# Retention chunks: per-head scores from 64 rows, per-head state products from 64 stationary columns

### Which function is being tuned?

```python
def step(s, inp):
    qb, kb, vb = inp
    scores = jnp.einsum('bhik,bhjk->bhij', qb, kb) * decay
    o = jnp.einsum('bhij,bhjv->bhiv', scores, vb) + jnp.einsum('bhik,bhkv->bhiv', qb * q_dec, s)
    s = s * c_dec + jnp.einsum('bhjk,bhjv->bhkv', kb * k_dec, vb)
    return s, o
```

### What was edited?

Scores: instead of one product over 128 rows and 256 masked columns into one bank, each head has a product over its own 64 rows and its 128 columns; head 0 goes to bank 4, head 1 to bank 5. The banks no longer alternate, so `a_ret` waits until VectorE has read the scores of the chunk before. State: instead of one product with 128 stationary and 256 moving columns, each head has one with 64 stationary columns and its own 128 moving columns, written to its half of the partitions in the same 128 columns of bank 6. VectorE updates the state of both heads in one operation and reads the scores from two banks.

```diff
         def a_ret(u, c):
...
             else:
                 pe.wait_ge(*sg.after("vg_ready", (u, c - 1)))
+                pe.wait_ge(*sg.after("awork", (u, c - 1)))
...
-            nc.tensor.transpose(ps[:, a, 0:128], pt[:, 1, s], ident)
+            nc.tensor.transpose(ps[:, 4, 0:128], pt[:, 1, s], ident)
             pe.wait_ge(*sg.after("qd_ready", (u, c)))
-            mm(ps[:, a, 128:384], pt[:, 1, s], qd(c), start=True, stop=True).then_inc(*sg.on("a_done", (u, c)))
+            for h in range(2):
+                q = slice(64 * h, 64 * h + 64)
+                ins = mm(ps[:, 4 + h, 128:256], pt[q, 1, s], qd(c)[q, 128 * h:128 * h + 128], start=True, stop=True)
+            ins.then_inc(*sg.on("a_done", (u, c)))
...
         def b_ret(u, c):
...
-            mm(ps[:, 6, 256:512], kd(c), vg(c)[:, 0:256], start=True, stop=True).then_inc(*sg.on("b_done", (u, c)))
+            for h in range(2):
+                q = slice(64 * h, 64 * h + 64)
+                ins = mm(ps[q, 6, 256:384], kd(c)[:, q], vg(c)[:, 128 * h:128 * h + 128], start=True, stop=True)
+            ins.then_inc(*sg.on("b_done", (u, c)))
...
         def a_work_r(u, c):
...
-            v.tensor_tensor(sT(c), ps[:, a, 128:384], C("decay", 256 * g, 256), ALU.mult).then_inc(*sg.on("awork", (u, c)))
+            v.tensor_tensor(heads(sT(c), 2), ps[:, 4:6, 128:256], heads(C("decay", 256 * g, 256), 2), ALU.mult).then_inc(*sg.on("awork", (u, c)))
...
         def b_work_r(u, c):
...
-            for h in range(2):
-                q = slice(64 * h, 64 * h + 64)
-                ins = stt(St[q, 0:128], St[q, 0:128], C("cdec", u - 4)[q], ps[q, 6, 256 + 128 * h:384 + 128 * h], ALU.mult,
-                          ALU.add)
-            ins.then_inc(*sg.on("bwork", (u, c)))
+            stt(St[:, 0:128], St[:, 0:128], C("cdec", u - 4), ps[:, 6, 256:384], ALU.mult,
+                ALU.add).then_inc(*sg.on("bwork", (u, c)))
```

More of the change, by code:

```diff
@@ L1051, in a_ret @@
         def a_ret(u, c):
-            s, a = cols(c), 4 + c % 2
+            s = cols(c)
             if c == 0:
@@ L2069, in a_work_r @@
         def a_work_r(u, c):
-            a, g = 4 + c % 2, u - 4
+            g = u - 4
             dve.wait_ge(*sg.after("a_done", (u, c)))
-            v.tensor_tensor(heads(kd(c), 2), heads(ps[:, a, 0:128], 2),
+            v.tensor_tensor(heads(kd(c), 2), heads(ps[:, 4, 0:128], 2),
                             C("kdec", 2 * g, 2).unsqueeze(2).to_broadcast([P, 2, 64]), ALU.mult)
-            v.tensor_tensor(sT(c), ps[:, a, 128:384], C("decay", 256 * g, 256), ALU.mult).then_inc(*sg.on("awork", (u, c)))
+            v.tensor_tensor(heads(sT(c), 2), ps[:, 4:6, 128:256], heads(C("decay", 256 * g, 256), 2), ALU.mult).then_inc(*sg.on("awork", (u, c)))
         def b_work_r(u, c):
```

### Where does the old version spend its time?

The page is one execution under the profiler, slowest core; times in us unless marked ns, Lnnn a source line. Parts: engine busy times, 40 slices in busy tenths (PEclk is TensorE's granted clock), DMA queues, the critical chain, the costliest instruction groups (busy, mean ns, idle before and its releaser), DMA issues.

```text
span 2714.6 us, 51113 instructions
## 1 busy us (share of the span) xinstructions
PE 2672.4 (98%) x18801; PEld 2625.4 (97%) x18801; DVE 1976.1 (73%) x2490; ACT 894.2 (33%) x1428; POOL 1254.0 (46%) x732
## 2 busy tenths in 40 slices
PE   9999999999999999999999999999999999999997
PEld 9999999989999999999999999999999999999997
DVE  7658887478866676667946598875787766677778
ACT  4443241134322232223424432312343322232333
POOL 2334233222665666666433333232226666666663
PEclk9999999999999999999999999999999999999999
DMA  4324333321211111111223344244111111111112
GB/s 165 129 77 158 137 114 127 118 65 32 64 54 47 47 47 47 54 54 47 71 87 104 113 141 143 84 141 134 42 47 48 47 47 60 49 47 47 47 62 92
DMA packets 74103, 219.60 MB, mean 81 GB/s; under 512 B 18480, under 2 KB 20144, under 8 KB 72896
## 3 DMA queue, kind: packets, MB, share of 16 engines
q1 hardware_dynamic: 69584, 202.27, 23.0%
q10 hardware_dynamic: 4368, 15.33, 1.9%
HBM read 176.35 MB, written 41.73 MB: 80 GB/s over the span
## 4 chain that ended last, share of the span: by engine, by line
PE 66%; issue 14%; POOL 8%; DVE 8%; DMA 2%; ACT 1%; PEld 1%; POOLq 0%; DVEq 0%; SPq 0%; ACTq 0%
PE ps L909 20%; PE ps L911 19%; PE ps L910 19%; POOL sb_w_lo L812 6%; DVE sb_pt L1950 2%; DMA sb_w_raw<-w 1%; DVE sb_x L1940 1%; PE ps L1043 1%; POOL sb_w_raw L855 1%; POOL sb_wsum L844 1%; PE ps L1158 1%; PE ps L1078 1%; PE ps L1079 1%; POOL sb_w_raw L851 1%; PE ps L1080 1%
## 5 line engine op out<-in xcount | busy, mean ns | idle before, releaser
L812 POOL TENSOR_TENSOR sb_w_lo<-sb_w_raw,sb_w_hi 128x512 fp32r<-128x512 f32 (+1 forms) x348 | 633.6, 1826 | 428.3 <-ACT sb_w_hi L1738 420.6
L909 PE MATMUL ps<-sb_p_hi,sb_w_hi 128*128 128x258 f32 (+1 forms) x2528 | 728.9, 288 | 7.2 <-POOL sb_w_lo L812 6.6
L911 PE MATMUL ps<-sb_p_hi,sb_w_lo 128*128 128x258 f32 (+1 forms) x2528 | 726.4, 287 | 0.0
L910 PE MATMUL ps<-sb_p_lo,sb_w_hi 128*128 128x258 f32 (+1 forms) x2528 | 725.8, 287 | 0.0
L809 POOL TENSOR_TENSOR sb_w_hi<-sb_w_raw,sb_ones 128x1024 fp32r<-128x1024 f32 (+1 forms) x92 | 180.4, 1961 | 846.7 <-PEq L906 733.8
L909 PE MATMUL ps<-sb_h_hi,sb_w_hi 128*128 128x344 f32 x1632 | 533.7, 327 | 4.1 <-DVE sb_h_lo L1902 1.6
L910 PE MATMUL ps<-sb_h_lo,sb_w_hi 128*128 128x344 f32 x1632 | 522.5, 320 | 0.0
L911 PE MATMUL ps<-sb_h_hi,sb_w_lo 128*128 128x344 f32 x1632 | 521.1, 319 | 0.0
L909 PEld LDWEIGHTS ps<-sb_p_hi,sb_w_hi 128*128 128x128 f32 x2528 | 478.0, 189 | 8.9 <-POOL sb_w_lo L812 7.6
L910 PEld LDWEIGHTS ps<-sb_p_lo,sb_w_hi 128*128 128x128 f32 x2528 | 479.4, 190 | 0.0
L911 PEld LDWEIGHTS ps<-sb_p_hi,sb_w_lo 128*128 128x128 f32 x2528 | 478.2, 189 | 0.0
(11 more groups left out here) (334 smaller groups left out, 3678.5 us busy)
## 6 DMA issues: line engine op xcount, KB each, us to landing
sb_w_raw<-w SPq DMA_DIRECT2D x178, 512.0 KB, 3.9
proj<-sb_ev SPq DMA_DIRECT2D x56, 516.0 KB, 3.0
sb_rawx<-w SPq DMA_DIRECT2D x44, 512.0 KB, 3.5
sb_pt<-proj SPq DMA_DIRECT2D x20, 516.0 KB, 5.2
sb_raw<-proj SPq DMA_DIRECT2D x16, 516.0 KB, 4.8
sb_raw<-proj ACTq DMA_DIRECT2D x16, 516.0 KB, 4.3
sb_ch<-cumT SPq DMA_DIRECT2D x32, 256.0 KB, 4.1
sb_raw<-ssd_state SPq DMA_DIRECT2D x4, 1024.0 KB, 6.2
```

Source lines behind the costliest of these rows:

```text
L812: return nc.gpsimd.tensor_tensor(o, a, h.bitcast(F32), ALU.subtract)
L909: mm(o, wh, ah, start=first, stop=False)
L910: mm(o, wh, al, start=False, stop=False)
L911: return mm(o, wl, ah, start=False, stop=last)
```

### What were the times without the change?

| | |
|---|---|
| time, median of 3 | 2723.92 us (2720.65 to 2724.24) |
| profiled execution, its time and span | 2716.7 us, 2714.6 us |
| TensorE busy | 2672.4 us (98%) |
| VectorE busy | 1976.1 us (73%) |
| ScalarE busy | 894.2 us (33%) |
| GpSimd busy | 1254.0 us (46%) |
| granted TensorE clock, share of full | 0.996 |

### What did the forecast say?

TensorE, busy for 98% of the span, was taken to bound the kernel. 64 groups at 0.15 to 0.37 us more each gave 10 to 24 us, about 13 expected: 2736 us, between 2718 and 2752.

### Did it help?

The kernel needs nearly the same time, 0.34% more.

The changed kernel takes 2732.1 us (2727.24 to 2737.69, 14 runs) against 2723.53 us of the kernel before (14 runs): ratio 1.0034, interval 1.0026 to 1.0041, that is (0.0026 and 0.0041 of 2723.53) 7.1 to 11.2 us slower. The granted clock isn't the reason: the runs at a clock of 0.994 have medians of 2731.8 us after (10 runs) and 2724.7 us before (11 of its 29 runs beside the experiments). The profiled execution took 2731.36 us, with a span of 2729.0 us and a granted clock of 0.994; that of before was shorter than its median (2716.7 us, clock 0.996), so the difference between the two profiled executions isn't the cost of the change.

What follows compares the result with a forecast made beforehand.

Steps and rivals of the forecast that it cites:

- The bound: Retention chunks: TensorE, busy for 98% of the span, passes a chunk's cost into the time almost one to one.
- The price of the passage: Each changed group: going into half-array products and out costs 0.37 us, read from the gates' half-array passes.
- The size: 64 changed groups, each 0.15 to 0.37 us more: 10 to 24 us slower, about 13 expected.
- the overlap: Four 128-column passes per group: 0.22 us side by side, 0.44 in series; group 0.59 with full overlap, 0.81 with none.
- The other side: Chunks enter and leave half-arrays freely, each group saves 0.22 us, time 2710 us; faster was given 0.15.

### Why was the prediction right?

**The main cause.** The change is 7.1 to 11.2 us slower (2732.1 against 2723.53 us) because each group of half-array products makes TensorE change the shape of its array twice, in and out, and that costs more than the halves give back. In the timeline of one chunk the way in and out costs a scores group 0.40 us (some 0.19 in, 0.21 out) and a states group 0.34 (0.14 in, 0.20 out), and running the halves side by side gives back 0.22. So a group went from 0.44 us to 0.62 and 0.56, about 0.3 us more per chunk; summed over all 32 chunks of the traces it is 8.8 us. Two runs show it from both sides. The same split into two products of 128 columns, same banks and wait, but over the full array took 2723.6 us, ratio 1.0000 (0.9989 to 1.0011): with no change of shape there is no loss that the time shows. Issuing every half-array group twice in a row took 2746.06 us, 14.0 above the change and so 0.22 per extra group, half of the 0.44 that its passes would take in a row: the halves do overlap, and the loss per group is fixed.

**The bound.** The prediction said that TensorE bounds the retention chunks, so that what a chunk costs it goes into the time. That held: TensorE's stretches around the changed groups grew by 8.8 us in sum, and the time by 8.6 by the medians. VectorE was freed of 10.9 us, and the prediction allowed 1 us at most for that; 0.7 us came back, where TensorE waits for the last state of a layer's first pair of heads (1.8 us before, 1.1 after).

**The price of the passage.** It was taken from a place that the change doesn't touch, the gates of the same kernel: eight half-array passes of 344 columns took 1.55 us, 1.18 at full overlap, so 0.37 for in and out. The new groups show 0.40 and 0.34. A fixed cost read from another place of the same trace carried over, from passes of 344 columns to passes of 128. That it also served for halves by columns, for which the kernel before had no group of 64 stationary columns over 128 rows, was not known beforehand; that the mean of the two new prices is again 0.37 is luck.

**The size.** The likeliest time was put at 2736 us, some 4 us too high, within the range of 2718 to 2752. The term mis-sized is the overlap: 0.15 us per group was expected at full overlap, 0.37 without any, "since short passes leave little time for four weight loads", and 3 to 4 us were added for that. The overlap was full. The four half loads of a scores group go out within 0.30 us from the first start to the last end (each 0.18), while four full ones took 0.53: the loads of two halves overlap as their products do. With 0.15 alone the sum is 9.6 us, inside the measured 7.1 to 11.2.

**The other side.** The rival was that the gates' 0.37 us is a wait of their own, so that the halves would save 14 us. It fell with the changed kernel's time, and its rows say why: ahead of the first half load there is a gap at the chunks (0.17 us) as at the gates (0.21 us), and in both the profile names no other engine that is waited for ("issue"). The Trainium skill (TensorEngine Tiling (Array Packing), Performance Considerations, When to Use Tiling) advises row tiling where the contracted size is 64 and column tiling where the stationary side has 64 columns. Both cases are met here; the trace agrees that the halves overlap, and the time, slower with the scores alone changed (2728.86 us, ratio 1.0025) and with the states alone changed (2728.61 us, ratio 1.0019), says that the advice doesn't hold for groups this short.

**What stays open.** By the rows some 0.09 us pass at each change before the next load starts, and 0.05 to 0.10 more before its columns go, a load that is otherwise hidden behind products. Why the load doesn't start earlier, no run shows. This division rests on records whose ends the profile models; no run measured its parts separately. A change straight from halves by rows to halves by columns was not measured either.

### What carries over to other kernels?

Count the changes of the array's shape, not only the passes: by the numbers of this kernel, half-array products pay only in groups longer than one pair. Here one way in and out costs 0.34 to 0.40 us and a pair of 128-column float32 products gives back 0.22; so by an estimate from these two numbers, two such pairs in one group (0.44 given back) would be needed to come out ahead, and a single pair between full products loses. The gates' groups are long enough: four pairs of 344-column passes there run in 1.55 us, where the eight one after the other would take 2.37 at the same rate. Look for a place where the kernel already does the thing, and read its price from the starts of the products around it, not from busy time.

### What did the runs show of the hardware?

- Halves by columns (128 rows, 64 stationary columns, written to the two halves of the partitions in one bank) overlap as fully as halves by rows in two banks: 0.22 us for four passes of 128 columns in both, where full-array passes take 0.44.
- One way into half-array products and out of them costs 0.40 us for halves by rows and 0.34 us for halves by columns. By an estimate from the records' starts and lengths the way out is alike (0.21 and 0.20 us) and the way in differs (0.19 and 0.14), by the 0.05 us by which the loads differ (184 and 134 ns).
- Across the change no weight load runs ahead of its product: the scores' load starts with its product's record, where the full array's load starts 0.11 us ahead of it.
- A float32 product of 256 columns and two of 128 with the same stationary block cost the same, 0.44 against 0.45 us (475.75 to 476.20 in the kernel with the split over the full array): twice as many loads cost 0.01 us.
